# Fewer products ahead of tile 0, an earlier fetch of tile 1, and a new order in the mixing's tail

**Profile.** How to read it: one execution, slowest core, us unless ns; L and a number is a source line. 1 busy time by engine, 2 the same in 40 slices (tenths; PEclk the granted TensorE clock), 3 DMA queues, 4 the chain that set the end, 5 groups by cost and what they waited for, 6 DMA issues and landing times.

```text
span 1380.4 us, 24310 instructions
## 1 busy us (share of the span) xinstructions
PE 1350.8 (98%) x9060; PEld 1211.8 (88%) x9060; DVE 994.7 (72%) x1995; ACT 831.6 (60%) x1857; POOL 234.5 (17%) x206
## 2 busy tenths in 40 slices
PE   8999989999999999999999999999999999999998
PEld 7675778999999898999999999999988888888886
DVE  5855867787777755499997787878766566656655
ACT  5545456875445644544459889898855555555554
POOL 1001110000010010299983222222100000000000
PEclk9999999999999999999999999999999999999999
DMA  7321136888994534455554444444455555555553
GB/s 248 130 100 61 62 111 213 277 288 268 332 340 165 172 125 141 141 182 171 182 169 151 142 151 142 150 144 148 147 192 181 180 186 186 192 186 185 193 187 123
DMA packets 68599, 243.04 MB, mean 176 GB/s; under 512 B 7734, under 2 KB 8001, under 8 KB 68161
## 3 DMA queue, kind: packets, MB, share of 16 engines
q1 hardware_dynamic: 67248, 235.44, 51.3%
q0 software_dynamic: 944, 5.75, 1.2%
q10 hardware_dynamic: 288, 0.30, 0.1%
HBM read 240.40 MB, written 1.05 MB: 175 GB/s over the span
## 4 chain that ended last, share of the span: by engine, by line
PE 92%; DVE 5%; ACT 1%; issue 1%; DMA 0%; POOL 0%; ACTq 0%; DVEq 0%
PE bank L405 27%; PE bank L407 26%; PE bank L406 26%; PE bank L919 4%; DVE w_lo L1404 1%; PE bank L527 1%; PE bank L507 1%; DVE rstd L1413 1%; PE bank L452 1%; PE bank L707 1%; PE bank L907 1%; PE bank L492 1%; PE bank L533 0%; PE bank L751 0%; DVE scratch L1784 0%
## 5 line engine op out<-in xcount | busy, mean ns | idle before, releaser
L1404 DVE TENSOR_TENSOR w_lo<-ring,w_hi 128x512 fp32r<-128x512 f32 x696 | 485.2, 736 | 178.9 <-ACT w_hi L997 165.9
L405 PE MATMUL bank<-h_hi,w_hi 128*128 128x256 f32 x1760 | 513.6, 292 | 7.8 <-DVE h_lo L1787 2.9
L406 PE MATMUL bank<-h_lo,w_hi 128*128 128x256 f32 x1760 | 498.9, 283 | 0.0
L407 PE MATMUL bank<-h_hi,w_lo 128*128 128x256 f32 x1760 | 498.6, 283 | 0.0
L997 ACT CAST w_hi<-ring 128x512 fp32r<-128x512 f32 x790 | 451.2, 616 | 56.5 <-PE bank L407 38.6
L405 PEld LDWEIGHTS bank<-h_hi,w_hi 128*128 128x128 f32 x1760 | 337.9, 192 | 20.7 <-issue 12.9
L406 PEld LDWEIGHTS bank<-h_lo,w_hi 128*128 128x128 f32 x1760 | 338.5, 192 | 1.5 <-issue 1.2
L407 PEld LDWEIGHTS bank<-h_hi,w_lo 128*128 128x128 f32 x1760 | 338.1, 192 | 0.0
L405 PE MATMUL bank<-w_hi,g_hi 128*128 128x512 f32 x512 | 202.5, 396 | 0.1
L406 PE MATMUL bank<-w_lo,g_hi 128*128 128x512 f32 x512 | 201.9, 394 | 0.0
L407 PE MATMUL bank<-w_hi,g_lo 128*128 128x512 f32 x512 | 201.8, 394 | 0.0
(11 more groups left out here) (331 smaller groups left out, 1533.6 us busy)
## 6 DMA issues: line engine op xcount, KB each, us to landing
ring<-in_tiles SPq DMA_DIRECT2D x140, 512.0 KB, 3.6
ring<-in_experts_u SPq DMA_DIRECT2D x128, 512.0 KB, 3.4
ring<-in_experts_v SPq DMA_DIRECT2D x128, 512.0 KB, 4.1
ada_w<-in_w_ada SPq DMA_DIRECT2D x64, 384.0 KB, 4.5
att<-in_att POOLq DMA_DIRECT2D x1, 2304.0 KB, 10.0
const<-in_const POOLq DMA_DIRECT2D x1, 1280.0 KB, 7.6
xT<-in_x SPq DMA_DIRECT2D x2, 512.0 KB, 5.8
const<-in_const POOLq DMA_DIRECT2D x2, 512.0 KB, 6.1
```

The source lines that it names most:

```text
L405: mm(out, weight[0], moving[0], start=start, stop=False, skip_group_check=skip)
L406: mm(out, weight[0], moving[1], start=False, stop=False, skip_group_check=skip)
L407: return mm(out, weight[1], moving[0], start=False, stop=stop, skip_group_check=skip)
L1404: tt(w_lo[:, j % 2, half(n)], ring[:, j % RING, half(n)], w_hi[:, j % 2, half(n)], ALU.subtract).then_inc(rest_by_vector, 1)
```

**Starting point.**

| | before |
|---|---|
| median of 3 runs | 1383.51 us |
| the profiled execution | 1381.66 us |
| its span | 1380.4 us |
| TensorE (PE) busy | 1350.8 us, 98% |
| VectorE (DVE) busy | 994.7 us, 72% |
| ScalarE (ACT) busy | 831.6 us, 60% |
| GpSimd (POOL) busy | 234.5 us, 17% |
| chain that ended last, by engine | PE 92%, DVE 5%, ACT 1%, issue 1% |
| share of L452, the products ahead of tile 0, in the chain | 1% |

**Reference program.**

```python
def first_block(x, ...):
    hn = rms_norm(x, norm_mix_pre)
    proj = (hn @ w_in).astype(f32)
    cv = short_conv3(proj[..., :N_CONV], conv_w, conv_b)
    ...
    h_m = (h_fwd + h_bwd).transpose(0, 2, 1, 3).reshape(B, S, M_WIDTH) * o_gate
    y_m = group_rms(h_m, M_HEADS, mlstm_norm_w)
    ...
    z = cv[..., OFF_HX1:OFF_HX1 + H_WIDTH] * two_sided_fft_conv(z, ...)
    z = cv[..., OFF_HX2:OFF_HX2 + H_WIDTH] * two_sided_fft_conv(z, ...)
    y_h = group_rms(z, H_GROUPS, hyena_norm_w)
    mix = jnp.concatenate([y_m, y_h], axis=-1).astype(x.dtype) @ w_out
    x = x + rms_norm(mix, norm_mix_post)
    hm = rms_norm(x, norm_mlp_pre)
    ff = jnp.square(jax.nn.relu(hm @ w_mlp_in)) @ w_mlp_out
    x = x + rms_norm(ff, norm_mlp_post)
    return x
```

**Modification.**

- TensorE makes 4 instead of 14 products on x ahead of tile 0.
- SyncE no longer waits for all of x between its fetches of tile 0 and tile 1.
- VectorE divides head 3 (`head_divide(3)`) ahead of the last side taps (`conv_sides(19)`).
- In the tail VectorE makes the rests of chunks 2 and 3 ahead of the group sums, and ScalarE rounds chunks 2 and 3 ahead of the group squares.
- The rest of tile 29 is made by GpSimd and not by VectorE.

```diff
+BY_GPSIMD = STREAM["out"] + 1
...
     def rest_at(j, n):
+        if j == BY_GPSIMD:
+            return rest_by_gpsimd, n + 1
         if FIRST_U <= j < FIRST_U + U_BEFORE_TURN:
-            return rest_by_gpsimd, 2 * (j - FIRST_U) + n + 1
-        return rest_by_vector, 2 * (j if j < FIRST_U else j - U_BEFORE_TURN) + n + 1
+            return rest_by_gpsimd, 2 * (j - FIRST_U) + n + 3
+        return rest_by_vector, 2 * (j - (j > BY_GPSIMD) - (U_BEFORE_TURN if j >= FIRST_U else 0)) + n + 1
...
                 nc.sync.dma_start(xT[:, DC // 2:DC, :], x_d[:, DC // 2:DC, :]).then_inc(x_loaded, 16)
-                nc.sync.wait_ge(x_loaded, 16)
...
         nc.tensor.wait_ge(x_half_loaded, 16)
-        for n in range(14):
+        for n in range(4):
             mm(banks[1][:, T:2 * T], xT[:, 0, 0:P], xT[:, 1, :], start=True, stop=True)
...
         for c in range(HC):
-            if c == 2:
-                for t in range(TT):
-                    nc.scalar.wait_ge(z2_ready, t + 1)
-                    act(prod[:, t, :], zx[:, 0, t, :], ACT.Square).then_inc(group_squared, 1)
             round_mixed(c, (0, 1, 2, 5)[c], col("mlstm_norm", c))
+        for t in range(TT):
+            nc.scalar.wait_ge(z2_ready, t + 1)
+            act(prod[:, t, :], zx[:, 0, t, :], ACT.Square).then_inc(group_squared, 1)
...
+        head_divide(3)
         conv_sides(19)
-        head_divide(3)
...
-        rest_tile(N_MIX + 1)
+        for c in range(2, HC):
+            rest_mixed(c, (0, 1, 2, 5)[c], col("mlstm_norm", c))
         for t in range(TT):
             nc.vector.wait_ge(group_squared, t + 1)
             nc.vector.tensor_reduce(group_sums[:, t, :], prod[:, t, :].rearrange("p (g c) -> p g c", g=GROUPS), AX.X,
                                     ALU.add).then_inc(group_summed, 1)
-        for c in range(2, HC):
-            rest_mixed(c, (0, 1, 2, 5)[c], col("mlstm_norm", c))
...
     def gpsimd_program():
...
+        def rest_tile(j):
+            for part in range(2):
+                nc.gpsimd.wait_ge(tile_rounded, part_at(j, part))
+                tt(w_lo[:, j % 2, half(part)], ring[:, j % RING, half(part)], w_hi[:, j % 2, half(part)],
+                   ALU.subtract).then_inc(rest_by_gpsimd, 1)
...
+        rest_tile(BY_GPSIMD)
         add_squares(DC - 1, 0, out_squared, 0)
```

More of the change, by code:

```diff
@@ L2116, in gpsimd_program @@
         nc.gpsimd.dma_start(keys[:, :, :], keys_d).then_inc(keys_loaded, 16)
[L2117 to L2122, removed]
         def hot_difference(g):
@@ L2132, in gpsimd_program @@
         for n in range(U_BEFORE_TURN):
-            rest_tile(n)
+            rest_tile(FIRST_U + n)
         nc.gpsimd.wait_ge(slots_ready, 2 * TT)
```

**Predicted.** TensorE was taken as busy for 98% of the span, so gains come only where its work stands behind something else. Start 3.4 plus tail 2.7 is about 6 us, 5.7 kept: 1377.8 us, range 1375.0 to 1381.0.

**Outcome.** New time over old: 0.9951, so close to no change.

The changed kernel takes 1375.89 us (median of 5 executions, 1374.72 to 1376.97), the kernel before 1383.07 us (median of 5, 1380.93 to 1384.0). The ratio is 0.9951, 95% interval 0.994 to 0.9963: 0.49% faster, 7.2 us by the medians and 6.8 by the ratio, which compares all executions. The profiled execution took 1376.23 us, with a span of 1374.9 us against 1380.4 us: the one pair of traces holds 5.5 us of the 7.2.

The account below looks back on a forecast made before the run.

Parts of the forecast that it names:

- a little for new waits: Allowance for small new waits: of about 6 us summed from start and tail, 5.7 us was kept.
- The start, 3.4 us: Start: fewer products and an earlier tile 1 fetch bring the first norm's chain about 3.4 us earlier, and the shift carries.
- Head 3's division first, 0.85 us: Mixing's tail: head 3 divided ahead of two side taps, which then run under ScalarE's squares; 0.85 us earlier.
- the rest of tile 29 goes to GpSimd, which is idle: Tail: tile 29's rest (1.28 us) moves to GpSimd, which has until 183 for about 2.8 us of work.
- The second transposes, 2.7 us earlier: Tail: transposes at 187.84 us before would wait only for group factors at about 185.1 us; 2.7 us earlier.
- The rival, 1388.5 us: Fewer products leave TensorE gaps; tiles 0 to 4 run at 0.21 us pitch, costing 10.8 us; chance of slower 0.03.

Follow-up runs that it names:

- The tail's part alone: Kernel before plus head 3's division first, chunks 2 and 3's rests and group squares reordered, tile 29's rest on GpSimd: 1379.58 against 1382.75 us, ratio 0.9975.
- the start's part alone: Kernel before with 4 instead of 14 products and no wait between the fetches of tiles 0 and 1: 1378.49 against 1382.75 us, ratio 0.9972.

**Why the prediction was right, and where its steps missed.**

Forecast were 1377.8 us (1375.0 to 1381.0), as 3.4 us from the start and 2.7 us from the mixing's tail, less a little for new waits. Measured were 1375.89 us, 7.2 us less than before by the medians and 6.8 by the ratio. The largest cause is the start: with 4 instead of 14 unread products and tile 1 fetched without the wait on x, and nothing else changed, the kernel took 1378.49 against 1382.75 us, 3.9 us less by the ratio of all executions. The tail's part alone took 1379.58 against the same 1382.75 us, 3.5 us less by the ratio. Together that is the whole within the intervals. The start acted as forecast. The tail's gain was only in part the forecast one: about 1.2 us of it is the new order, and the rest goes with TensorE's clock, which the forecast did not have.

**The start, 3.4 us: right in mechanism and size.** Tile 0 was to start near 8.9 us and started at 8.87; tile 1 was to be rounded from 10.3 and was from 10.52; the sum of squares was to be ready at 15.8 and was at 16.0; the chain behind it moved by 3.22 us in the pair of traces, and by 3.4 us with the start's part alone. The four products took 3.78 us instead of 3.4, which cost nothing visible. That both halves are needed was implied and is now shown, by one trace each: with fewer products alone the gain is 1.2 us, because the sum of squares still hangs on the landing of tile 1; with the earlier fetch alone it is nothing, because the sum then waits for TensorE until 20.3 us.

**What the forecast of the start left out.** Fourteen products ahead of tile 0 took 7.76, 8.38, 8.73 and 9.30 us in four traces: TensorE first made 3 or 4 records a microsecond and then 6 or 7, and the turn came at about 8.6, 9.6, 10.6 and 11.6 us in these traces, in the order of the durations. The column of the granted clock reads 1.00 there; that the slow part is the lower clock is read from the pitch of the products, 0.21 us for tile 0's first in the changed kernel, as in the tail where the granted clock was 0.50. In those traces the gate weights' rest started at 23.26 to 24.80 us. With 4 products and the early fetch it started at 20.48, 20.51 and 20.69 us. The slow stretch is still there (tile 0's first products follow at 0.21 us and, from 10.9 us, at 0.12), but the critical path now goes through the DMA, ScalarE and VectorE. By the means (24.0 and 20.6 us) that is 3.4 us. The page "TensorE: Matmul & The Clock Gate" of the Trainium skill (Part 1) says that the default state is throttled and that activity releases it; the trace agrees, with its slow products first (0.21 us) and fast ones (0.12 us) from 10.9 us on.

**Head 3's division first, 0.85 us: 0.27 us came.** Measured from the last convolution tile's scaling to the root of the head norm, the distance fell from 5.45 to 5.18 us. The step that failed is "the rest of tile 29 goes to GpSimd, which is idle". GpSimd's two subtractions ran from 172.15 to 174.65 us, and VectorE's gating multiplication of head 3, recorded from 173.88 us, ended only at 174.94: 1.06 instead of 0.42 us, and the head norm waits for it. With GpSimd's rest held back until the head norms were done it took 0.43 us, the distance to the head norm's root fell to 4.55 us (the 0.85 us of the forecast), and the second transposes came 0.6 us sooner behind the gating. One execution of that kernel took 1376.2 us, so this gain is seen in the trace and not in the time. The page "SBUF — State Buffer" of the Trainium skill (section "SBUF: two separate sides") says that a VectorE operation with two SBUF inputs and a GpSimd operation that reads SBUF exclude each other for a whole instruction. The trace agrees: VectorE's scalings from PSUM beside the same subtraction kept their 0.61 us, and only the multiplication of two SBUF operands was held up; it ended 0.3 us behind GpSimd's second half, which is less than its own 0.42 us (spans on GpSimd are rough).

**The second transposes, 2.7 us earlier: 2.4 us came, but half of it was not the order.** Counted from the scaling of the last convolution tile they moved from 15.64 to 13.21 us. The path is the forecast one: the wait of 1.46 us is gone, and the transposes wait 1.24 us for the chunks scaled by the group factors. But the forecast read all of the old distance as waits and work. In fact TensorE ran the half tiles ahead of the transposes at half clock from 181 to 187 us. With the order of before and only 15 unread products in TensorE's gaps, the distance was 14.43 us at full clock. The order (head 3's division, rests of chunks 2 and 3 ahead of the group sums, a rest less on VectorE) gives the other 1.2 us. That the sum of 2.7 came so near is in part luck: half of it hung on a clock that the forecast did not count.

**The clock, not in the sum at all.** In the pair of traces a fall of the clock in the inverse transform took 1.6 us back at 161 to 164 us, and the absence of one between 403 and 416 us (granted clock 1.00 against 0.87) gave 1.4 us that the change does not touch. With the start's 3.3 and the tail's 2.4 us these make the span's 5.5. Over all executions the mean granted clock is 0.990 to 0.997 in 31 of the kernel before, 0.993 to 0.996 in 6 with the start's part alone, 0.996 to 0.999 in 9 with the tail's part alone, and 0.997 to 0.998 in 5 of the whole change. So the higher clock comes with the tail's part, and that is the best reading of why it is worth 3.5 us where its order gives 1.2. Keeping TensorE at work in the old tail's gaps, with the order as before, gave 0.12% (0.03 to 0.21%), about 1.7 us, of the missing 2.3; the interval is wide, and the rest is not accounted for. Whether the later fall, at 403 to 416 us, is also tied to the tail stays open: it was there in the four traces with the tail as before (10.8 us from one reciprocal to the next) and absent in the four with the tail changed or filled (9.46 us), and nothing in those traces connects the two.

**The rival, 1388.5 us,** was that with fewer products ahead TensorE meets gaps and makes tiles 0 to 4 at half clock. It did not come: no idle time is recorded for TensorE's products between 5.5 and 15.7 us, and their pitch was 0.12 us from 10.9 us on. With fewer products alone there was a gap, 1.91 us ahead of tile 1, and the pitch behind it was 0.12 us too.

**What to carry to other kernels.**

Work that is put ahead of the first tile to fill time should end before that tile's inputs are there: here ten products too many and one wait too early hid each other, and only removing both gave the gain. When a part of a forecast is read from a stretch of the trace, look at the granted clock of that stretch first: a distance measured at half clock is no measure of the order's cost. And an idle GpSimd is not free: before giving it a subtraction, look at which VectorE operations with two SBUF operands stand beside it on the critical path. Starting it after them gave back 0.6 us of the tail in the trace here.

**What the runs showed of the hardware that was not expected.**

- One kernel's executions differ in mean granted clock by up to 0.7% (0.990 to 0.997 in 31 executions of the kernel before), and its times go with it: 1385.4 us at 0.990, 1380.5 to 1383.7 us at 0.996. A single pair of traces can put over a microsecond in a place that the change doesn't touch.
- TensorE's clock fell behind short gaps: before the fall at 161 us in the changed kernel it had been busy 1.25 of the 2 us up to 160 us. With the start's part alone it had been busy 1.40 of the same 2 us, and the clock stayed up. The clock fell in this work in four of eight traces, with the kernel's work there the same in all.
- A VectorE multiplication with both inputs in SBUF was held up beside a GpSimd subtraction: 1.06 and 1.05 us in the two traces where they met, 0.42 or 0.43 us in the six others.
